# Merge stage, first group: head squares shared by ScalarE and VectorE, another order of turns and products

### What does this kernel compute?

```python
def _merge(h_a, o_gate, na_out, merge, g_norm, w_a, w_b, w_o):
    bn, nh, L, dv = h_a.shape
    ha = _rmsnorm(h_a.transpose(0, 2, 1, 3), g_norm.reshape(NH_A, DV_A)).reshape(bn, L, D_A)   # per head of 128
    ha = ha.astype(o_gate.dtype) * jax.nn.sigmoid(o_gate)
    g_a, g_b = jnp.split(jax.nn.sigmoid(merge), 2, axis=-1)
    return (g_a * (ha @ w_a) + g_b * (na_out @ w_b)) @ w_o
...
mix_x = _merge(hx_a, px['o_a'], na_x, px['merge'], mlstm_norm_g[l], w_branch_a[l], w_branch_b[l], w_out[l])
x_new = x + g1[:, None] * mix_x
hx2 = _rmsnorm(x_new, norm2_g[l]) * (1.0 + sc2[:, None]) + sh2[:, None]
```

### What was edited?

For tiles 0 to 3 ACT squares and sums heads 0 to 3, and DVE heads 4 to 7 (a multiply into `tX` and a reduction). In the first group PE turns the four attention tiles between the gate products, then runs the products with `Wb` for n = 0 to 3 (`y` numbers 1, 3, 5, 7), turning one mLSTM tile after each, and then the other twelve. ACT squares tiles 2 and 3 before the sigmoids of tile 2. DVE's order changes to match, as does that in which it reads the first eight products. SP issues the load of the merge gates `sgT` (2048 KB) behind the loads of attention tiles 2 and 3. Groups 1 to 7 keep their order.

```diff
+Y_FIRST = (1, 3, 5, 7, 0, 2, 4, 6, 8, 9, 10, 11, 12, 13, 14, 15)
+Y_READ = (1, 3, 0, 2, 5, 4, 7, 6, 8, 9, 10, 11, 12, 13, 14, 15)
...
             # POOL, rstd_h
                     po.wait_ge(s_sq, squared[('h', t)] + 1)
+                    if t < 4:
+                        po.wait_ge(s_sqd, 2 * t + 2)
...
             # SP
                 load_w(Wb, g.Bb, 0, s_wb)
-                load_sg(0)
                 load_na(2)
                 load_na(3)
+                load_sg(0)
                 load_w(Wb, g.Bb, 1, s_wb)
...
             # PE, gate_o
-                        if i == 0 and s < 2:
+                        if i == 0:
                             turn_tile('na', s)
-                        if s >= 2:
+                        elif s >= 2:
                             turn_tile('ha', 4 * i + s - 2)
 
                 gate_o(0)
-                for s in (2, 3):
-                    turn_tile('na', s)
-                    turn_tile('ha', s)
                 for i in range(NGRP):
-                    pe.wait_ge(s_haT, 4 * (i + 1))
-                    for n in range(8):
...
+                    for q, j in enumerate(y_order(i)):
+                        n = j // 2
+                        b = free_bank('y', i, j)
+                        if j % 2 == 0:
+                            pe.wait_ge(s_haT, 4 * (i + 1))
+                            pe.wait_ge(g.s_wa[n // 4], 16)
+                            # 8 matmuls with Wa and haT
+                        else:
+                            pe.wait_ge(s_naT, 4 * (i + 1))
+                            pe.wait_ge(s_wb[n // 4], 16)
+                            # 8 matmuls with Wb and naT
                         mm.then_inc(s_mm, 1)
+                        if i == 0 and q < 4:
+                            turn_tile('ha', q)
...
             # ACT
-                    for h in range(8):
+                    for h in range(4 if t < 4 else 8):
                         a = ac.activation(... func=AF.Square, accum_out=hst[:, t % 2, 0, h:h + 1])
...
                 squares_h(0)
                 squares_h(1)
-                gates_o(0)
-                copy_ha(2)
-                copy_ha(3)
+                gate_o(0, 0)
+                gate_o(0, 1)
+                squares_h(2)
+                squares_h(3)
+                gate_o(0, 2)
+                copy_ha(0)
+                gate_o(0, 3)
+                for t in (1, 2, 3):
+                    copy_ha(t)
...
             # DVE
+                def head_squares(t):
+                    ve.wait_ge(s_htl[t % 4], 16)
+                    part = tX[:, 0, (t % 2) * 512:(t % 2 + 1) * 512]
+                    ve.tensor_tensor(out=part, in0=Ht[:, t % 4, 512:1024], in1=Ht[:, t % 4, 512:1024], op=ALU.mult).then_inc(s_sqd, 1)
+                    ve.wait_ge(s_sqd, 2 * t + 1)
+                    if t >= 2:
+                        ve.wait_ge(s_hms, t - 1)
+                    ve.tensor_reduce(out=hst[:, t % 2, 0, 4:8], in_=part.rearrange("p (h e) -> p h e", h=4), axis=AX.X, op=ALU.add).then_inc(s_sqd, 1)
...
+                head_squares(0)
+                head_squares(1)
                 norm_h(0)
                 copy_na(0)
+                head_squares(2)
                 norm_h(1)
                 copy_na(1)
                 gate_h(0)
+                head_squares(3)
+                norm_h(2)
+                copy_na(2)
                 gate_h(1)
-                norm_h(2)
                 norm_h(3)
-                copy_na(2)
+                copy_na(3)
                 gate_h(2)
-                copy_na(3)
                 gate_h(3)
```

More of the change, by code:

```diff
@@ L1525, in tile_rows, with y_order, y_read_order @@
     return slice(128 * own_tile(t), 128 * own_tile(t) + 128)
+Y_FIRST = (1, 3, 5, 7, 0, 2, 4, 6, 8, 9, 10, 11, 12, 13, 14, 15)
+Y_READ = (1, 3, 0, 2, 5, 4, 7, 6, 8, 9, 10, 11, 12, 13, 14, 15)
+def y_order(i):
+    return range(16) if i else Y_FIRST
+def y_read_order(i):
+    return range(16) if i else Y_READ
 def merge_uses():
@@ L1553, in gate_o @@
             add('o', i, 2 * s + 1)
-            if i == 0 and s < 2:
+            if i == 0:
                 turned('na', s)
-            if s >= 2:
+            elif s >= 2:
                 turned('ha', 4 * i + s - 2)
     gate_o(0)
-    for s in (2, 3):
-        turned('na', s)
-        turned('ha', s)
     for i in range(NGRP):
-        for n in range(8):
[L1565 to L1568, removed]
+        for q, j in enumerate(y_order(i)):
+            add('y', i, j)
+            if i == 0 and q < 4:
+                turned('ha', q)
+            if i >= 1 and j % 2 and j // 2 in X_TURN:
+                turned('x', 4 * (i - 1) + X_TURN[j // 2])
+        for q, j in enumerate(y_read_order(i)):
+            use[first[('y', i, j)]].count = dve - 15 + q
         if i + 1 < NGRP:
@@ L1607, in stage_merge @@
     s_mm, s_ra, s_rv, s_mix = sm.one("bank_done"), sm.one("bank_read_act"), sm.one("bank_read_dve"), sm.one("mix_ready")
+    s_sqd = sm.one("h_squares_dve")
     s_xn, s_xms, s_xrs, s_x2, s_hx2 = [sm.one(n) for n in ("xn_ready", "x_meansq", "x_rstd", "x_scaled", "hx2_ready")]
@@ L1681, in pool_prog @@
                     for n in range(8):
-                        po.wait_ge(s_rv, use[first[('y', i, 2 * n + 1)]].count)
+                        po.wait_ge(s_rv, max(use[first[('y', i, 2 * n + h)]].count for h in range(2)))
                         po.tensor_tensor(out=mixT[:, n, :], in0=tAB[:, n % 2, 0, :], in1=tAB[:, n % 2, 1, :], op=ALU.add).then_inc(s_mix, 1)
@@ L1838, in gate_o @@
                             mm.then_inc(s_mm, 1)
-                        if i == 0 and s < 2:
+                        if i == 0:
                             turn_tile('na', s)
-                        if s >= 2:
+                        elif s >= 2:
                             turn_tile('ha', 4 * i + s - 2)
                 gate_o(0)
-                for s in (2, 3):
-                    turn_tile('na', s)
-                    turn_tile('ha', s)
                 for i in range(NGRP):
-                    pe.wait_ge(s_haT, 4 * (i + 1))
[L1850 to L1854, removed]
-                        mm.then_inc(s_mm, 1)
[L1856 to L1863, removed]
@@ new lines, in pe_prog @@
+                    for q, j in enumerate(y_order(i)):
+                        n = j // 2
[3 more added lines that the diff above has]
+                            pe.wait_ge(g.s_wa[n // 4], 16)
+                            for dc in range(8):
+                                mm = pe.matmul(b[:], lhsT=Wa[:, n // 4, dc, (n % 4) * 128:(n % 4 + 1) * 128], rhs=haT[:, dc, :], start=(dc == 0), stop=(dc == 7))
+                        else:
+                            pe.wait_ge(s_naT, 4 * (i + 1))
+                            pe.wait_ge(s_wb[n // 4], 16)
+                            for dc in range(8):
+                                mm = pe.matmul(b[:], lhsT=Wb[:, n // 4, dc, (n % 4) * 128:(n % 4 + 1) * 128], rhs=naT[:, dc, :], start=(dc == 0), stop=(dc == 7))
+                        mm.then_inc(s_mm, 1)
+                        if i == 0 and q < 4:
+                            turn_tile('ha', q)
+                        if i >= 1 and j % 2 and n in X_TURN:
@@ L1994, in vec_prog @@
                     ve.wait_ge(s_sgl, 16 * (i + 1))
-                    for n in range(8):
+                    for q, j in enumerate(y_read_order(i)):
+                        n, h = j // 2, j % 2
                         if 8 * i + n >= 2:
                             ve.wait_ge(s_mix, 8 * i + n - 1)
[L1998 to L2001, removed]
+                        ve.wait_ge(s_mm, done('y', i, j))
+                        ve.tensor_tensor(out=tAB[:, n % 2, h, :], in0=bank('y', i, j)[:], in1=sgT[:, 8 * h + n, :], op=ALU.mult).then_inc(s_rv, 1)
+                        if i >= 1 and q % 2:
                             if n in (0, 1):
@@ L2005, in vec_prog @@
                                 copy_hx2(4 * i - 4 + (3, 4, 6, 7).index(n))
-                        if i + 1 < NGRP and n in (4, 6):
-                            norm_h(4 * i + 2 + n // 2)
+                        if i + 1 < NGRP and q in (9, 13):
+                            norm_h(4 * i + 4 + q // 13)
                     if i + 1 < NGRP:
```

### What did one profiled run look like?

The page is one execution under the profiler, slowest core; times in us unless marked ns, Lnnn a source line. Parts: engine busy times, 40 slices in busy tenths (PEclk is TensorE's granted clock), DMA queues, the critical chain, the costliest instruction groups (busy, mean ns, idle before and its releaser), DMA issues. The chain is left out here.

```text
span 3310.3 us, 66206 instructions; the slowest of 8 cores (3282.8 to 3310.3 us)
## 1 busy us (share of the span) xinstructions
PE 3038.3 (92%) x21869; PEld 1510.0 (46%) x21869; DVE 1426.3 (43%) x3271; ACT 1337.7 (40%) x2956; POOL 1156.3 (35%) x944
## 2 busy tenths in 40 slices
PE   2599999999988999799887699999799999999999
PEld 1244444444545666444544344444344444444444
DVE  1254555555643444355877466666511111111111
ACT  1144444545667989366766333333111011101100
POOL 1054444443544000144443489898600100110011
PEclk7799999999999999799998899999899999999999
DMA  8938899866854443585453676754571110110111
GB/s 205 171 97 188 204 175 199 161 156 157 215 139 123 117 123 103 168 271 185 158 201 107 229 200 191 209 187 169 200 157 58 64 33 32 64 64 20 45 51 39
DMA packets 235242, 466.25 MB, mean 141 GB/s; under 512 B 24384, under 2 KB 103264, under 8 KB 231328
## 3 DMA queue, kind: packets, MB, share of 16 engines
q1 hardware_dynamic: 198816, 419.42, 41.4%
q0 software_dynamic: 36096, 42.60, 10.3%
HBM read 352.28 MB, written 176.36 MB: 160 GB/s over the span
## 5 line engine op out<-in xcount | busy, mean ns | idle before, releaser
L339 PE MATMUL pP<-ARB,hxT 128*128 128x512 bf16 x1920 | 437.4, 381 | 13.6 <-DVE spare L469 13.6
L339 PE MATMUL pP<-WA,hxT 128*128 128x512 bf16 (+1 forms) x2112 | 383.3, 333 | 37.2 <-DMA WA<-w_in 25.6
L2161 ACT ACTIVATE sgl<-pG 128x512 f32<-128x512 f32 x176 | 105.1, 597 | 764.7 <-PE pG L2135 764.7
L2095 POOL TENSOR_TENSOR xo<-xo,z 128x512 f32<-128x512 f32 x64 | 80.9, 1264 | 831.5 <-DVE z L2180 831.5
L2172 DVE TENSOR_TENSOR ARB<-pU,sgl 128x512 bf16<-128x512 f32 x176 | 121.7, 691 | 492.6 <-PE pU L2140 483.3
L2152 PE MATMUL pO<-Wd,ARB 128*128 128x512 bf16 x1408 | 305.2, 379 | 0.0
L339 PEld LDWEIGHTS pP<-ARB,hxT 128*128 128x128 bf16 x1920 | 184.2, 98 | 233.8 <-issue 25.9
L339 PEld LDWEIGHTS pP<-WA,hxT 128*128 128x128 bf16 x2112 | 173.7, 98 | 231.6 <-issue 49.4
L970 PE MATMUL pMg<-ARB,W5m 128*128 128x512 bf16 x1024 | 254.9, 395 | 17.6 <-ACT GT L1076 10.8
L2152 PEld LDWEIGHTS pO<-Wd,ARB 128*128 128x128 bf16 x1408 | 137.9, 98 | 166.0
L1460 ACT ACTIVATE ARW<-pS 128x768 bf16<-128x768 f32 (+1 forms) x256 | 191.8, 799 | 45.5 <-PE pS L1388 42.9
(11 more groups left out here) (245 smaller groups left out, 5459.0 us busy)
## 6 DMA issues: line engine op xcount, KB each, us to landing
xt<-x SPq DMA_DIRECT2D x96, 512.0 KB, 9.9
ARW<-w_mod SPq DMA_DIRECT2D x12, 2048.0 KB, 17.0
Vt<-VB SPq DMA_DIRECT2D x272, 65.0 KB, 2.2
Vr<-VA SPq DMA_DIRECT2D x67, 258.0 KB, 4.9
VA<-VAo SPq DMA_DIRECT2D x66, 258.0 KB, 5.0
SG<-GT SPq DMA_DIRECT2D x32, 512.0 KB, 5.0
HS<-H SPq DMA_DIRECT2D x32, 512.0 KB, 3.4
Ht<-HS SPq DMA_DIRECT2D x32, 512.0 KB, 8.7
```

Of the source, the lines that this page charges most:

```text
L339: mm = pe.matmul(bank[:, 0:w], lhsT=hxT[:, T % RING, kc, :], rhs=WA(u.kind)[:, kc, c0:c0 + w], start=(kc == 0), stop=(kc == 7))
L2161: ac.activation(out=sgl[:, q % 3, :], in_=pG[q % 3][:], func=AF.Silu).then_inc(s_sil, 1)
```

### What were the times without the change?

| | |
|---|---|
| device time, median of 3 runs | 3307.74 us (3301.53 to 3307.76) |
| the profiled execution: its own time | 3311.94 us |
| its span on the slowest core (core 3) | 3310.3 us |
| spans of all cores | 3282.8 to 3310.3 us |
| granted TensorE clock, mean | 0.960 to 0.965 |
| PE busy over the span | 3038.3 us (92%) |
| DVE, ACT, POOL busy | 43%, 40%, 35% |
| core 3, 1830 to 1845 us: PE busy, granted clock, DMA share | 13.44 of 15.00 us, 0.86, 0.90 |
| core 3, 1845 to 1860 us | 7.54 of 15.00 us, 0.77, 0.97 |
| core 3, 1860 to 1875 us | 7.29 of 15.00 us, 0.55, 0.96 |
| core 3, 1875 to 1900 us | 25.00 of 25.00 us, 1.00, 0.36 |

### Faster or slower?

New time over old: 0.9971, so close to no change.

The changed kernel takes 0.9971 times the kernel before (95% interval 0.996 to 0.9981). On a median of 3306.2 us before that is 9.6 us, about 3296.6 us; the prediction was 3299 us. Its plain median over all executions is 3357.81 us because in six of the twelve one die or both ran at a lower granted clock; the ratio leaves such executions out, of either kernel. The profiled execution took 3295.83 us, and its slowest core (core 6) spans 3294.3 us.

A forecast was written before the change was run, and what follows sets the result against it. PE bounds the kernel except where it waits, as for mLSTM tiles in the merge. Four products done (6.9 us), earlier start (about 1) and slow first product hidden (1.7) sum to 9 to 10 us, 9 kept: 3299 us, range 3290 to 3307.

The forecast's parts named there:

- The early products: First group of the merge: four products fill PE's wait, starting about 1856 us, after attention tile 3's copy behind DVE's fourth normalising.
- the first `Wa` product: First group: after four early products and four turns, PE reaches the next product near 1869.5 us, about when it did before.
- The sum: Gain in the merge's first group from four products, earlier start and slow first product: 9 to 10 us, 9 kept.
- 6.9 us for four products: Gain from products already done in PE's wait: four starts in its steady row, 1.73 us apart.
- 1 us for the start: Gain of about 1 us from the earlier start in the merge's first group.
- 1.7 us for the slow first product: Gain of 1.7 us because the slow first product, about 3.6 us after PE's idling, now falls in the wait.
- Halved squares: ACT's squares of 2.46 us a tile, shared with DVE, give about 1.2 us; tile 3's root some 4 us earlier.
- DVE's half: DVE's share of the squares, estimated to cost it about 1.3 us a tile.
- The last gated tile: mLSTM tile 3 in the first group, gated and ready near 1860 instead of 1868 us.
- The strongest way to the other side: DVE collides with POOL, attention loads land late, product row starts after 1878 us: 3315 us; slower by over 0.2% had 0.08.

### Why was the prediction right, and what it credited wrongly?

The main cause of the 9.6 us: before the change PE reached its first `y` product about 40 us into the merge, with nothing of it done, because its own program made it wait at each mLSTM tile in turn (7.19 us at the third), and ACT squared the last tile behind a copy that had to wait for one of those turns. The new order of the engines' work takes both away, and four products fill the wait that is left. The time from the first gate product to the first `z` product fell from 84.45 to 74.40 us (median of the cores), and it reached the end: 10.7 us were there at the first FFN product, and from there the slowest core took 920.1 us before and 920.6 us after. With the new order alone the stretch was 78.90 us (5.55 us gained) and the kernel took 0.9984 times the kernel before (interval 0.9973 to 0.9995). That order has parts on PE, ACT, DVE and SP; no run took PE's, ACT's or DVE's part alone, so that the turns and ACT's squares are what counts in it is read from the waits in the traces. The early products add 3.2 us with the squares on ACT, 3.65 us with them shared. The sharing adds 1.3 us with early products, 0.85 us without, and 1.2 us on the old order, where the kernel took 1.0002 times the kernel before (0.999 to 1.0013). The three figures of the sharing are about as large as the spread of one kernel's cores (1.2 us in the changed kernel), but all have one sign.

The steps, one by one:

- The early products were to start about 26 us into the merge, held by attention tile 3's copy behind DVE's fourth normalising. Right: 26.70 us. There is luck in it, since that normalising follows tile 3's root, which was early for another reason than the one given (below). With that copy moved ahead of the normalising they started at 23.30 us, and the stretch fell to 70.40 us.
- PE was to reach the first `Wa` product about when it did before, with four products done. Right: 39.00 us after 39.90 us. The sum had 6.9 us for four products, 1 us for the start and 1.7 us for the slow first product. Measured are 0.9 us for the start, and 9.15 us less from there to the first `z` (44.55 to 35.40 us). Four starts 1.73 us apart make 6.9 us of these; the slow start accounts for the rest, since before the first two products stood 3.36 and 2.31 us apart where 1.73 us is the steady distance (2.2 us together).
- Halved squares were to let tile 3's root come some 4 us earlier. Nearly that came (24.46 to 20.73 us), but the reason was wrong. With the sharing alone the root moved by 0.83 us, with the order alone by 2.16 us. With all squares on ACT in the new order, tile 3's last square was done at 1829.24 us on one core, and POOL took the squares up only at 1832.86 us, after its scaling of another tile: there POOL's own work sets the root. This is the step that failed: the prediction gave the earlier root to the halved squares and did not count the order as a gain of its own. DVE's half cost 1.38 us a tile (0.69 and 0.69 us), as foreseen (1.3 us).
- The last gated tile was to be ready near 30 us instead of 38 us. That missed by almost 5 us: 34.64 us after 36.99 us (medians). DVE gates tiles 2 and 3 into the buffers of tiles 0 and 1, which PE turns only behind an early product; it waited 4.39 and 0.95 us for that on the slowest core. With the early products taken out the tile was ready at 30.77 us. The miss did not change the time, since on the slowest core each tile is still ready before PE asks for its turn.
- The sum credits the four products with 6.9 us. That is true of the row as it stands, but not what they are worth: without them PE reaches the first `Wa` product at 33.45 us instead of 39.00, so taking them out costs 3.65 us, not 6.9.
- The strongest way to the other side had attention tiles landing late. With the merge gates' load (2048 KB) put back ahead of them the wait for attention tile 2 grew from 1.36 to 8.75 us, up to 11.0 us on a core, and still the stretch was only 1.5 us longer. DVE's added square of tile 3 (0.68 us) stood beside a multiply of POOL that took 2.74 us where others take 2.34 us, and the normalising beside a multiply took 3.28 us, as in the kernel before. This did not lengthen the path by more than the squares saved, since without the sharing the stretch was 1.3 us longer.

### What carries over to other kernels?

- Products that fill a wait are worth less than their own time when the work they stand before (here the turns that free DVE's buffers) is what ends the wait. Cost them by what PE would reach without them: here 3.65 us instead of 6.9 us.
- In a chain over several in-order engines, first look at what each engine's program puts ahead of the last tile. The new order (squares ahead of sigmoids, mLSTM turns out of the gate products, DVE's and the loads' order to match) gave 5.55 us without a shorter instruction; halving the squares gave about 1 us.
- When one wait remains, look at what its releaser did just before: attention tile 3 was turned 7.9 us ahead of its copy, and one swapped pair of lines on DVE took another 4.0 us off the stretch (the kernel took 0.9957 times the kernel before, 0.9938 to 0.9977).

### What did the runs show of the hardware?

TensorE's clock after a wait depends on how the idle time is cut. In the changed kernel PE stood idle 8.37 us, the granted clock fell, and the product behind it took 3.41 us at a granted 0.55 (most of it at 1.2 GHz). With the merge gates loaded first, one core stood idle 3.75 us, worked for 6.19 us at a granted 0.72, and then stood idle 2.58 us; there the same product ran at a granted 1.00 (2.4 GHz) and took 1.89 us. All eight cores show the same, whatever the first wait: 3.75 to 11.03 us idle, gate products, 1.05 to 2.58 us idle, and 1.89 us for the product. In the changed kernel it took 2.99 to 3.57 us on every core, right behind waits of 3.62 to 9.60 us. The clock had come back during gate products that had time to spare. A short last wait is not enough by itself: in the kernel before it was 1.48 to 1.94 us, and the product behind it took 3.19 to 3.57 us on every core; on the slowest core PE had done little but transposes since waits of 7.19 and 2.07 us. The last two of these stretches on core 5 (columns: us, busy us and count of PE, PEld, DVE, ACT and POOL, granted clock, DMA share, GB/s):

```profile
1832.67:1835.25 2.58, 0.00 (x1) 0.03 (x1) 2.33 (x2) 0.00 (x0) 1.36 (x2) 1.00 0.87 314
1835.25:1837.10 1.85, 1.85 (x11) 0.90 (x12) 0.00 (x0) 0.00 (x0) 1.64 (x1) 1.00 1.02 430
```

The Trainium skill, "TensorE: Matmul & The Clock Gate", section "What's actually happening", says that a gate sets this clock to 1.2 or 2.4 GHz by how busy the engine has lately been. These two traces agree (3.41 us after 8.37 us idle, 1.89 us after 2.58 us).

A DVE normalising, which reads two SBUF tensors, did not share with a POOL multiply that does so too; it stood behind it. On the slowest core of the changed kernel the normalising took 1.25 us alone; started 0.14 us after POOL's multiply of 2.34 us it took 3.28 us, and it ended 1.08 us after POOL did (1855.55 beside 1854.47 us). The Trainium skill, "SBUF — State Buffer", section "SBUF: two separate sides", states an exclusive lock on the port pair that the two engines share, with the second one blocked until the first is done; the trace agrees, as 2.34 and 1.25 us one after the other make 3.59 us, and 3.42 us passed from POOL's start to DVE's end. POOL worked without a gap from 1838.54 us to the end of the last root at 1852.18 us, some of its operations stretched beside DVE's, while ACT had finished its half of the last tile's squares by 1842.1 us and DVE its half by 1847.9 us. That this stretching makes the last root late is read from that trace; no run tested it.

Cores that run the same program waited very differently for the same load: with the gates loaded first, 3.8 and 4.3 us on the two cores whose merge began first (1809.1 and 1817.6 us), and 7.4 to 11.0 us on the other six. That earlier cores meet less traffic of the others would fit, but no run tested it.
